# Start-up vectors on two other queues, three modulation blocks ahead of the transposes, and Wout's splits behind the last attention output

### What does this kernel compute?

```python
def sandwich_layer(x, ctx, c, c_ctx, mixer, ffn, last, w_mod, b_mod, g_pre_mix, g_post_mix, g_pre_ffn, g_post_ffn):
    m_lat = jnp.split(jax.nn.silu(c)[:, None, :] @ w_mod + b_mod, N_MOD, axis=-1)
    m_ctx = jnp.split(jax.nn.silu(c_ctx) @ w_mod + b_mod, N_MOD, axis=-1)
    y_lat, y_ctx = mixer(modulate(x, g_pre_mix, m_lat[0], m_lat[1]),
                         modulate(ctx, g_pre_mix, m_ctx[0], m_ctx[1]), last)
    x = x + m_lat[2] * rms_norm(y_lat, g_post_mix)
    ...
def even_mixer(...):
    ...
    y_lat = jnp.concatenate([o_a, o_b], axis=-1) @ w_out
```

### What was edited?

The even layer's vectors and c, c_ctx are issued by SyncE ahead of x, the odd layer's vectors by GpSimd, and ScalarE issues none. TensorE turns the odd layer's vectors later, into another bank, and multiplies the first three w_mod blocks ahead of the three tiles of normed rows. In the attention, ScalarE splits Wout's slots 0 and 1 at steps `pairs + 1` and `pairs + 3` and slot 2 later, and VectorE splits slots 0 to 2 at `pairs + 3`; before, both did them at `pairs - 1`, `pairs` and `pairs + 3`. The waits on `misc_loaded` grow to nine transfers.

```diff
@@ -411,8 +411,14 @@
                     act.activation(out_blocks(hh, g), o_part(g).rearrange("p (k n) -> p k n", n=P), ACT.Copy).then_inc(s["oth"], 1)
                 if at == pairs + 3:
                     gate()
-                if plan["even"] and at in (pairs - 1, pairs, pairs + 3):
-                    split_to(WOUT0_S + min(at - pairs + 1, 2))
+                if plan["even"] and at in (pairs + 1, pairs + 3):
+                    split_to(WOUT0_S + at - pairs - 1)
+
+        def load_vectors(eng, layer, rows, loaded):
+            eng.dma_start(rows[0:48, :], a[f"{layer}_b_mod"].rearrange("o (r p) -> (o r) p", p=P)).then_inc(loaded, 16)
+            for i, g in enumerate(("pre_mix", "post_mix", "pre_ffn", "post_ffn")):
+                eng.dma_start(rows[48 + 8 * i:56 + 8 * i, :],
+                              a[f"{layer}_g_{g}"].rearrange("o (r p) -> (o r) p", p=P)).then_inc(loaded, 16)
 
         block = ctx.enter_context(nc.Block())
 
@@ -420,6 +426,9 @@
         @block.sync
         def _(sp):
             sp.dma_start(const[:], a["constants"]).then_inc(const_loaded, 16)
+            sp.dma_start(vrow0[80:88, :], a["c"].rearrange("o (r p) -> (o r) p", p=P)).then_inc(vec_loaded, 16)
+            sp.dma_start(vrow0[88:96, :], a["c_ctx"].rearrange("(r p) -> r p", p=P)).then_inc(vec_loaded, 16)
+            load_vectors(sp, "e", vrow0, vec_loaded)
             sp.dma_start(x_lat[:], a["x"].rearrange("o (t p) d -> p (o t) d", p=P)).then_inc(x_loaded, 16)
             sp.dma_start(x_ctx[:], a["ctx"].rearrange("o (t p) d -> p (o t) d", p=P)).then_inc(x_loaded, 16)
 
@@ -572,6 +581,7 @@
             for i, name in enumerate(("e_g_q", "e_g_k")):
                 pool.dma_start(qk_gain[:, i, :], bass.AP(a[name].tensor, 0, [[0, P], [1, DH]])).then_inc(misc_loaded, 16)
             pool.dma_start(sink_row[:], bass.AP(a["e_sink"].tensor, 0, [[0, P], [1, 8]])).then_inc(misc_loaded, 16)
+            load_vectors(pool, "o", vrow1, misc_loaded)
             pool.dma_start(w_router[:], a["o_w_router"].rearrange("o (k p) e -> p (o k) e", p=P)).then_inc(misc_loaded, 16)
 
 
@@ -737,14 +747,7 @@
                 hi(first + 3 * chunks + 1, item_turns)
 
 
-            for layer, rows in (("e", vrow0), ("o", vrow1)):
-                act.dma_start(rows[0:48, :], a[f"{layer}_b_mod"].rearrange("o (r p) -> (o r) p", p=P)).then_inc(vec_loaded, 16)
-                for i, g in enumerate(("pre_mix", "post_mix", "pre_ffn", "post_ffn")):
-                    act.dma_start(rows[48 + 8 * i:56 + 8 * i, :],
-                                 a[f"{layer}_g_{g}"].rearrange("o (r p) -> (o r) p", p=P)).then_inc(vec_loaded, 16)
-            act.dma_start(vrow0[80:88, :], a["c"].rearrange("o (r p) -> (o r) p", p=P)).then_inc(vec_loaded, 16)
-            act.dma_start(vrow0[88:96, :], a["c_ctx"].rearrange("(r p) -> r p", p=P)).then_inc(vec_loaded, 16)
-            act.wait_ge(st["vt"], 2)
+            act.wait_ge(st["vt"], 1)
             act.activation(silu_c[:], ps[:, 0, 80:96].rearrange("p (j k) -> p k j", j=2), ACT.Silu).then_inc(st["silu_c"], 1)
             act.wait_ge(st["silu_c"], 1)
             act.activation(cond[:].rearrange("p k (j n) -> p k j n", j=2),
@@ -1111,8 +1114,8 @@
                         dve.wait_ge(s["oth"], g + 1)
                         dve.tensor_tensor(out_blocks(hl, g), o_part(g).rearrange("p (k n) -> p k n", n=P),
                                           out_blocks(hh, g).bitcast(F32), ALU.subtract).then_inc(s["otl"], 1)
-                    if plan["even"] and at in (pairs - 1, pairs, pairs + 3):
-                        split_to(WOUT0_S + min(at - pairs + 1, 2))
+                    if plan["even"] and at == pairs + 3:
+                        split_to(WOUT0_S + 2)
                     if plan["even"] and att_take(at) == 3:
 
                         dve.wait_ge(mods["taken"], 4)
@@ -1122,11 +1125,12 @@
 
             dve.wait_ge(st["silu_c"], 1)
             dve.tensor_copy(vt[:, 0, :], ps[:, 0, 0:80]).then_inc(st["vec"], 1)
-            dve.tensor_copy(vt[:, 1, :], ps[:, 0, 96:176]).then_inc(st["vec"], 1)
-            dve.wait_ge(st["vec"], 2)
             scale, modulate, split = norm_parts(norms[0], range(TILES), 0, 0, f_tmp, f_mod, (2, 4, 6, 2))
             for i in range(TILES):
                 scale(i)
+            dve.wait_ge(st["vt"], 2)
+            dve.tensor_copy(vt[:, 1, :], ps[:, 1, 0:80]).then_inc(st["vec"], 1)
+            dve.wait_ge(st["vec"], 2)
             mod_take(0, 0)
             dve.wait_ge(mods["taken"], 1)
             coefficients(0, 0, gate=False)
@@ -1138,7 +1142,7 @@
                     split_to(WIN0_S)
                 split(i)
                 split_to(WIN0_S + 1 + (i > 0))
-            dve.wait_ge(misc_loaded, 64)
+            dve.wait_ge(misc_loaded, 16 * 9)
             by_pair = sink_row[:].rearrange("p (i c) -> p c i", i=2)
             chain.add(dve.tensor_copy(sink[:].rearrange("p (c i) -> p c i", i=2), by_pair))
             chain.add(dve.tensor_scalar(neg_sink[:].rearrange("p (c i) -> p c i", i=2), by_pair, -1.0, None, ALU.mult))
@@ -1700,17 +1704,19 @@
                 pe.wait_ge(s["otl"], plan["groups"])
 
 
-            pe.wait_ge(vec_loaded, 16 * 12)
+            pe.wait_ge(vec_loaded, 16 * 7)
             pe.wait_ge(const_loaded, 16)
             pe.transpose(ps[:, 0, 0:96], vrow0[:], ident[0:96, 0:96]).then_inc(st["vt"], 1)
-            pe.transpose(ps[:, 0, 96:176], vrow1[:], ident[0:80, 0:80]).then_inc(st["vt"], 1)
             pe.wait_ge(st["silu_c"], 1)
-            pe.wait_ge(st["vec"], 2)
-
+            pe.wait_ge(st["vec"], 1)
+            pe.wait_ge(mods["cond"], 1)
+            mod_rows(0, 0, range(3))
+            pe.wait_ge(misc_loaded, 16 * 9)
+            pe.transpose(ps[:, 1, 0:80], vrow1[:], ident[0:80, 0:80]).then_inc(st["vt"], 1)
             norm0_banks = (2, 4, 6, 2)
             norm(norms[0], 3, norm0_banks, f_tmp)
-            pe.wait_ge(mods["cond"], 1)
-            mod_rows(0, 0, range(KD))
+            mod_rows(0, 0, range(3, KD))
+            pe.wait_ge(st["vec"], 2)
             mod_turn(0, 0)
             norm(norms[0], 1, norm0_banks, f_tmp, 3)
 
@@ -1828,7 +1834,7 @@
                 for k in range(KD):
                     ins = pe.transpose(ps[:, 2 * i + k // 4, (k % 4) * P:(k % 4 + 1) * P], h_row[:, i, k * P:(k + 1) * P], ident)
                 ins.then_inc(h_norm["turned"], 1)
-            pe.wait_ge(misc_loaded, 64)
+            pe.wait_ge(misc_loaded, 16 * 9)
             for i in range(2):
                 pe.wait_ge(h_norm["copied"], i + 1)
                 for k in range(KD):
```

### What does the profiler show before the change?

How to read it: one execution, slowest core, us unless ns; L and a number is a source line. 1 busy time by engine, 2 the same in 40 slices (tenths; PEclk the granted TensorE clock), 3 DMA queues, 4 the chain that set the end, 5 groups by cost and what they waited for, 6 DMA issues and landing times.

```text
span 1926.9 us, 25805 instructions
## 1 busy us (share of the span) xinstructions
PE 1833.7 (95%) x9288; PEld 1463.3 (76%) x9288; DVE 1341.7 (70%) x1131; ACT 1096.5 (57%) x1037; POOL 83.8 (4%) x113
## 2 busy tenths in 40 slices
PE   4999989999999999978799999999999999999997
PEld 2856568788778888757688888888888888888875
DVE  2565547544654463374688888888888888888877
ACT  3234535443544352343477777777777777777765
POOL 2010003100000000120100000000000000000100
PEclk8999999999999999999899999999999999999999
DMA  9356888955466544223499999999999999999993
GB/s 354 139 204 234 310 215 272 329 194 178 150 197 191 180 152 139 58 56 120 163 382 371 381 382 364 388 376 378 377 366 388 368 387 376 366 388 356 387 359 147
DMA packets 261793, 535.82 MB, mean 278 GB/s; under 512 B 34176, under 2 KB 79408, under 8 KB 261728
## 3 DMA queue, kind: packets, MB, share of 16 engines
q1 hardware_dynamic: 253264, 506.96, 73.8%
q0 software_dynamic: 8176, 27.91, 4.3%
q10 hardware_dynamic: 288, 0.09, 0.0%
HBM read 511.82 MB, written 23.07 MB: 278 GB/s over the span
## 4 chain that ended last, share of the span: by engine, by line
PE 89%; DVE 5%; ACT 2%; issue 2%; DMA 2%; SPq 0%; ACTq 0%; POOL 0%; DVEq 0%
PE ps L1433 26%; PE ps L1435 26%; PE ps L1434 26%; PE ps L1451 2%; PE ps L1636 1%; PE ps L1655 1%; PE ps L1612 1%; PE ps L1894 1%; DVE wlo L935 1%; DMA raw<-in_e_w_mod 1%; PE ps L1470 1%; DVE neg_max L1069 1%; PE ps L1670 1%; DMA o_bias<-bias_scratch 1%; ACT whi L650 0%
## 5 line engine op out<-in xcount | busy, mean ns | idle before, releaser
L935 DVE TENSOR_TENSOR wlo<-raw,whi 128x2048 fp32r<-128x2048 f32 x428 | 978.3, 2291 | 308.7 <-ACT whi L650 307.8
L650 ACT ACTIVATE whi<-raw 128x2048 fp32r<-128x2048 f32 x428 | 819.5, 1918 | 372.5 <-PE ps L1435 366.9
L1433 PE MATMUL ps<-whi,hh 128*128 128x512 f32 x1504 | 596.7, 397 | 14.3 <-DVE wlo L935 7.0
L1435 PE MATMUL ps<-wlo,hh 128*128 128x512 f32 x1504 | 589.2, 392 | 0.0
L1434 PE MATMUL ps<-whi,hl 128*128 128x512 f32 x1504 | 588.7, 391 | 0.0
L1433 PEld LDWEIGHTS ps<-whi,hh 128*128 128x128 f32 x1504 | 284.2, 189 | 73.4 <-DVE wlo L935 7.7
L1435 PEld LDWEIGHTS ps<-wlo,hh 128*128 128x128 f32 x1504 | 284.0, 189 | 60.0
L1434 PEld LDWEIGHTS ps<-whi,hl 128*128 128x128 f32 x1504 | 284.6, 189 | 56.7
L1433 PE MATMUL ps<-whi,m_hth 128*128 128x512 f32 x448 | 177.6, 396 | 1.9 <-DVE m_htl L1365 1.9
L1435 PE MATMUL ps<-wlo,m_hth 128*128 128x512 f32 x448 | 177.7, 397 | 0.0
L1434 PE MATMUL ps<-whi,m_htl 128*128 128x512 f32 x448 | 177.7, 397 | 0.0
(11 more groups left out here) (236 smaller groups left out, 1487.7 us busy)
## 6 DMA issues: line engine op xcount, KB each, us to landing
raw<-in_o_w_gate SPq DMA_DIRECT2D x224, 512.0 KB, 5.3
raw<-in_o_w_up SPq DMA_DIRECT2D x224, 512.0 KB, 5.7
raw<-in_o_w_down SPq DMA_DIRECT2D x224, 512.0 KB, 5.1
raw<-in_e_w_mod SPq DMA_DIRECT2D x48, 512.0 KB, 9.0
raw<-in_o_w_mod SPq DMA_DIRECT2D x48, 512.0 KB, 6.2
raw<-in_e_w_gate SPq DMA_DIRECT2D x44, 512.0 KB, 4.0
raw<-in_e_w_up SPq DMA_DIRECT2D x44, 512.0 KB, 5.0
raw<-in_e_w_down SPq DMA_DIRECT2D x44, 512.0 KB, 4.4
```

The source lines that it names most:

```text
L650: act.activation(whi[:, n % SPLIT, :], raw[:, s % RAW, :], ACT.Copy).then_inc(hi_ready, 1)
L935: dve.tensor_tensor(wlo[:, n % SPLIT, :], raw[:, s % RAW, :], whi[:, n % SPLIT, :].bitcast(F32), ALU.subtract).then_inc(lo_ready, 1)
L1433: pe.matmul(out, lh, rh, start=start, stop=False)
L1435: return pe.matmul(out, lh, rl, start=False, stop=stop)
```

### How fast was the old version?

| | |
|---|---|
| median of 3 runs | 1928.17 us (1925.79 to 1928.38) |
| profiled execution | 1928.64 us, its span 1926.9 us |
| TensorE (PE) busy | 1833.7 us, 95% |
| VectorE (DVE) busy | 1341.7 us, 70% |
| ScalarE (ACT) busy | 1096.5 us, 57% |
| mean granted TensorE clock | 0.984 |
| chain that ended last | PE 89%, DVE 5%, ACT 2%, issue 2%, DMA 2% |

### Did it help?

About level: a run takes 0.16% less time than it did.

The changed kernel takes 1924.95 us (median of 12 runs, 1922.48 to 1928.16) against 1928.1 us for the kernel before (12 runs, 1924.34 to 1932.0). The ratio is 0.9984 with a 95% interval of 0.9976 to 0.9992, or 1.5 to 4.6 us less. The profiled execution took 1924.42 us and its span is 1922.7 us, against 1926.9 us before.

What follows compares the result with a forecast made beforehand. It took waits for e_w_mod blocks on a full queue to bound the start, and TensorE, busy nearly to the end, after the first Wout product. -2.9 + 1.2 = -1.7, so about 1926.4 us, range 1923.3 to 1928.8.

Steps and rivals of the forecast that it cites:

- The larger of its two terms: End of the even attention: without two Wout splits in the way, the first Wout product comes 2.9 us earlier.
- the smaller one: Start, up to the first modulated rows: seven issues ahead of x bring block 7 later, about 1.2 us net loss.
- The prediction's reading of which wait would be last: End of even attention: gate copies end near 259.4 us, first VectorE split near 259.8, first Wout product about 259.85.
- the split that now stands behind the last output: Even attention's end: 2.29 us split behind hl eats the gain; with the weight stream delayed, about 1930 us; slower: 0.05.
- The prediction's small credit: Start, weight queue at 30 to 32 us: a 338 GB/s dip, possibly from late slot release, worth 0.3 us.

### Why was the prediction right on the time, and where its terms were off?

The prediction was 1926.4 us (1923.3 to 1928.8), most likely within 0.2% of before; 1924.95 us lies in the range and is 0.16% less. The measured fall of the medians, 3.15 us, is nearly twice the 1.7 us that its sum gave, and in the profiled pair 1.6 us of the gain come from a stretch that no term names (below). That the time lies in the range is so in part luck. The larger of its two terms had the right sign and was 1.0 us too small; the smaller one has its cause in the trace, and its size is not settled.

**The main cause is the place of Wout's first splits at the end of the even attention.** With the later splits alone, and the old start, the kernel took 1924.72 us against 1927.45 us (ratio 0.9981, 0.9969 to 0.9994), as large a gain as that of the whole change (0.9984). With the new start alone it took 1929.62 us (1.0007, 0.9994 to 1.0020), no gain, and the whole change, which adds only the later splits to that, is 4.7 us under it.

**The attention's end: 2.9 us predicted, 3.9 measured.** From the last exponentials to the first Wout product the time fell from 14.21 to 10.30 us, with the old start and with the new one alike. The prediction had counted ScalarE's split (1.91 us) ahead of mod_row (the row of modulation values that TensorE waits for and turns) and VectorE's second split (2.29 us) ahead of the last output's copy. The step that failed is that it kept the durations of TensorE's own work as they were. In the kernel before, TensorE stood 2.71 us idle for mod_row, and behind that wait its granted clock was half (PEclk 0.55 at 252 to 254 us); the turn of mod_row took 1.12 us, and 0.66 us after the change. With only that one split put back the wait was 2.72 us, the clock 0.50, and the stretch 13.12 us. Of its 2.8 us, 1.8 are the split, by which the turn of mod_row moved behind the last exponentials (3.72 against 1.92 us), and the other 1.0 is TensorE at half clock. The page "TensorE: Matmul & The Clock Gate" of the Trainium skill, section "HAM oscillation — how this bites in real kernels", describes a kernel whose waits for transfers, of about 3 to 5 us, leave the array's next work at the slow clock. Here a shorter wait, 2.7 us for a copy, did the same, with 0.50 granted.

The prediction's reading of which wait would be last was also a little off. It had the first VectorE split end last, ahead of it the second of the two copies that form the gates; in the changed kernel TensorE waited for that gate copy (1.16 us, released by ScalarE at 261.17), and the split had ended at 261.02. So the split that now stands behind the last output, which the prediction held able to eat the gain, cost nothing there.

**The start: 1.2 us of loss predicted; block 7 came 2.2 us later in the profile and 0.6 us later in another execution.** The reason held in the traces: multiplying three blocks early gave back nothing on a full queue (412 GB/s at 18 to 20 us before, 406 after), and seven issues ahead of x keep the large transfers back. x was issued 2.46 us later (3.89 against 1.43), not 2.9, as these issues took 0.28 to 0.38 us each and not 0.42. At 4 to 6 us the transfers moved 38 GB/s where they had moved 345. The prediction's small credit, 0.3 us for a dip at 30 to 32 us that could show the late release of the first slots, has nothing firm to rest on: two other executions with the old start, whose first products began only 0.5 to 0.6 us earlier, had no dip there (410 and 406 GB/s). When the even layer's vectors were put back on ScalarE's queue, with the early blocks kept, that window moved 379 GB/s and block 7 was multiplied at 34.04 us instead of 36.48, though the kernel's median fell by only 0.3 us (1924.64 against 1924.95). The Trainium skill's page "DMA: Bandwidth & Descriptors", section "Issuing engines are not separate DMA queues", says that transfers started from different engines share the same 16 DMA engines, and that issuing on several at once saves only the issuing time. Here that saving is the 2.46 us at the head of the stream. The term's size is not settled: with the same start code block 7 came at 36.48 us in one execution and 34.86 in another, against 33.53 to 34.27 in three with the old start. In the execution with 34.86 us the block also ran at full clock (1.06 us instead of 1.93), and the first product of the input projection then came at 44.73 us, inside the 44.14 to 44.88 us of the old starts, where the profile of the changed kernel has 47.22. So the new start brought the block later each time, but what of it reaches the end differs by more than the term, and the medians show no loss clear of the noise: the new start goes with 0.2 us more where the splits are late (1924.95 against 1924.72) and 2.2 us more where they are early (1929.62 against 1927.45).

**What reached the end, and what stays open.** In the two profiles the first Wout product moved by -1.44 us, while the spans differ by -4.2 us. More than half of the rest came between the odd attention and the experts: the lead was 1.5 us at 866 us and 3.1 us at 893 us of the kernel before. TensorE's granted clock over the 7 us of its slow spell there was 0.52 before (880 to 887 us) and 0.76 after the change (879 to 886 us), but it was 0.51 to 0.52 again with the splits alone, with the start alone and with the even vectors on ScalarE's queue. This part is therefore not put down to the change. That a gain at the attention's end does reach the end was seen with the later splits alone: 4.5 us of lead at the first Wout product (0.5 us of it from a quicker start), and a span 3.8 us shorter (1923.1 us). Whether the whole change gains more than 1.44 us on the average because of such spells, or because its start is mostly quicker than in the profiled execution, is open.

### What carries over to other kernels?

Before a prefetch or split is put into idle time near the end of a stage, look at what stands behind it in the same engine's queue: a 1.9 us instruction that nobody needed yet held a 0.6 us copy that TensorE was waiting for. Price such a wait with the slower clock of what follows it, here 1.0 us on top of 1.8. And look whether the transfer queue is full before buffers are released earlier: at 406 to 412 GB/s it gained nothing here, while seven small issues put ahead of the first large one held that back by 2.46 us.

### What did the runs show of the hardware that was not expected?

- At the turn of mod_row a wait of 2.7 us on TensorE went with half clock behind it in each of the three kernels that had it (the kernel before, the new start alone, the first split put back), and none of the three that waited 0.92 us (the changed kernel, the splits alone, the even vectors on ScalarE's queue) showed it. The turn (TensorE's transposes of mod_row) took 1.11 to 1.12 us in the former and 0.65 to 0.66 in the latter.
- The early blocks went with a later fall of the clock. In the three starts that multiply three blocks ahead of the normed rows the granted clock was 0.95 to 1.00 at 35 to 36 us, and in the three starts as before it was already 0.50 there. In two of the three new starts block 7 came by then and ran at full clock, 1.06 us instead of 1.93; in the third it came at 36.48 us, with 0.50 granted at 36 to 38 us.
- Half-clock spells came at other places when the splits moved. In the four kernels with VectorE's later splits the granted clock at 516 to 520 us was 0.65 to 0.85, and in the two with the old ones it was 1.00.
